# Decode attention: whole key pages on 128 partitions, maps combined in rows, values by indirect transfers

### Which function is being tuned?

```python
def _diff_weights(s, lam):
    p = jax.nn.softmax(s, axis=-1)
    return p[:, :, 0] - lam * p[:, :, 1]

def _attn_sample(q, k_new, v_new, k_past, v_past, lam):
    Sd = q.shape[1]
    P = k_past.shape[1]
    scale = QK_DIM ** -0.5
    s_past = jnp.einsum('bqhmd,bkhmd->bhmqk', q, k_past).astype(F32) * scale
    s_new = jnp.einsum('bqhmd,bkhmd->bhmqk', q, k_new).astype(F32) * scale
    causal = jnp.tril(jnp.ones((Sd, Sd), dtype=bool))
    s_new = jnp.where(causal, s_new, -jnp.inf)
    w = _diff_weights(jnp.concatenate([s_past, s_new], axis=-1), lam)
    return (jnp.einsum('bhqk,bkhv->bqhv', w[..., :P], v_past.astype(F32))
            + jnp.einsum('bhqk,bkhv->bqhv', w[..., P:], v_new.astype(F32)))

# in the layer
q, k, v, xl, gl = _split_proj(xs, w_in[l])
k_past = cache_k[l, page_table].reshape(Bd, past, N_HEADS, 2, QK_DIM)
v_past = cache_v[l, page_table].reshape(Bd, past, N_HEADS, V_DIM)
o = _head_rmsnorm(_attn_sample(q, k, v, k_past, v_past, lam), subln_g[l], lam_init)
...
xs = _layer_norm(DEEPNORM_ALPHA * xs + _merge(o, y_lru, w_out[l]), ln1_g[l], ln1_b[l])
...
f = _hier_moe(tok, ...)   # 32 experts, all tokens of both groups
```

### What was edited?

A page of keys is now one transfer over 128 partitions: partition 32 q + r gets token 4 r + q of the page, 2 KB, so that a sequence has 8 key transfers. The queries are laid out block-diagonally over the four quadrants of 32 partitions, a quadrant and its 8 rows each, for one map at a time. So a row holds one quadrant's tokens, and the two maps lie side by side in it (in two banks) in place of in other rows. The row maximum and the sum are therefore taken over the four quarters with the matrix `same`, the exponential is two instructions with a bias each, and VectorE combines the maps in place (`ratio`) before the transposes: three blocks of 128 or less are transposed in place of five. The transposes now come behind the next sequence's scores in TensorE's order. The values come by two indirect transfers per sequence, where each partition gets one contiguous piece of 8 KB (four tokens); their row numbers are worked out by VectorE from the page table, once. The value products have 8 weight columns in place of 16, and as many matmuls as before.

```diff
-        def pages(*parts):
-            return [area(at + g * W, W) for at, n in parts for g in range(n)]
-
         kbufs = [area(at, NPG, W) for at in (A_WIN + NPG * W, A_V1, A_WIN, A_XL)]
-        vpages = [pages((A_QZ + NH * SEQ, 4), (A_K1, 4)), pages((A_V, 8)), pages((A_KN, 4), (A_VN, 4))]
+        vhalf = [[area(at, 4, W) for at in half] for half in ((A_QZ + NH * SEQ, A_K1), (A_V, A_V + 4 * W), (A_KN, A_VN))]
         assert 4 * W <= NH * T and A_QZ + NH * SEQ + 4 * W <= A_X
         ktnew = area(A_KTN, NH, TS)
         qrep = area(A_LN, 4, NB * NH * SD)
         qcur = [area(at, NH, 4, 32) for at in (A_BD + W, A_PT + 5 * P)]
-        pes = [area(A_QZ, 9 * 64), area(A_QZ + 576, 9 * 64)]
-        pT = area(A_PT, 5, P)
+        pes = [area(A_QZ + 576 * i, 2, 288) for i in range(2)]
+        pT = area(A_PT, 3, P)
...
-        coef = small(6)
-        swap, half01 = small(P), small(2)
+        rowmax, spread, least, sums, zinv, ratio = small(2), small(4, 2), small(2, 2), small(2, 2), small(2, 2), small(1)
+        same, quarter, quadrant = small(P), small(4), small(4)
+        vidx, rowno, rowi = small(2 * NB).bitcast(I32), small(1), small(1).bitcast(I32)
...
                 for g in range(NPG):
-                    page = ck[bass.ds(at[g] * PAGE, PAGE), :].rearrange("(j w r) c -> w r j c", j=2, w=2)
-                    for w in range(2):
-                        to = 64 * w + 32 * (g % 2)
-                        sp.dma_start(kbufs[KBUF[b]][to:to + 32, g // 2 * 2:g // 2 * 2 + 2, :], page[w]).then_inc(s_kin[KBUF[b]][g // 4], 16)
+                    page = ck[bass.ds(at[g] * PAGE, PAGE), :].rearrange("(r q) c -> q r c", q=4)
+                    sp.dma_start(kbufs[KBUF[b]][:, g, :], page).then_inc(s_kin[KBUF[b]][g // 4], 16)
...
-            cv = A["cache_v"][0].rearrange("n s h d -> (n s) (h d)")
+            cv = A["cache_v"][0].rearrange("n (r q) h d -> (n r) (q h d)", q=4)
             n_phys = A["cache_v"].shape[1]
 
             def values(b, ready):
-                at = [q.value_load(ptab[0:1, bass.ds(b * NPG + g, 1)], min_val=0, max_val=n_phys - 1) for g in range(NPG)]
                 ready()
-                for g_ in range(NPG):
-                    q.dma_start(vpages[b % 3][g_], cv[bass.ds(at[g_] * PAGE, PAGE), :]).then_inc(s_vin[b % 3], 16)
+                for j in range(2):
+                    q.indirect_dma_start(out=vhalf[b % 3][j].rearrange("p q c -> p (q c)"), out_offset=None, in_=cv,
+                                         in_offset=bass.IndirectOffsetOnAxis(ap=vidx[:, 2 * b + j:2 * b + j + 1], axis=0),
+                                         bounds_check=32 * n_phys - 1, oob_is_err=False).then_inc(s_vin[b % 3], 16)
...
-            q.wait_ge(s_pt, 16)
+            q.wait_ge(s_dc, 1)
             values(0, lambda: q.wait_ge(s_ends, 1))
...
-                for m in range(2):
-                    for a in range(2):
-                        g.tensor_scalar(qcur[b % 2][:, :, 2 * m:2 * m + 2, 16 * a + SD * m:16 * a + SD * m + SD].rearrange("p h c s -> p c h s"),
-                                        qrep[:, 2 * m:2 * m + 2, b * NH * SD:(b + 1) * NH * SD].rearrange("p c (h s) -> p c h s", s=SD),
-                                        half01[:, a:a + 1], None, ALU.mult).then_inc(s_qc, 1)
+                for r in range(4):
+                    g.tensor_scalar(qcur[b % 2][:, :, :, SD * r:SD * r + SD].rearrange("p h c s -> p c h s"),
+                                    qrep[:, :, b * NH * SD:(b + 1) * NH * SD].rearrange("p c (h s) -> p c h s", s=SD),
+                                    quadrant[:, r:r + 1], None, ALU.mult).then_inc(s_qc, 1)
...
             def sample_scores(b):
                 if b:
                     pe.wait_ge(s_exs, b)
-                for w in range(2):
+                for m in range(2):
+                    half = slice(64 * m, 64 * m + 64)
                     for h in range(NH):
-                        mm(ps[32 * h:32 * h + 32, w, 256:288], qd[:, b, h, :], ktnew[:, h, 32 * w:32 * w + 32], start=True, stop=True)
+                        mm(ps[32 * h:32 * h + 32, m, 256:288], qd[half, b, h, :], ktnew[half, h, b // 4 * 32:b // 4 * 32 + 32], start=True, stop=True)
                 pe.wait_ge(s_qc, 4 * b + 4)
                 pe.wait_ge(s_kt4, 4 * b + 4)
                 for c in range(4):
                     for h in range(NH):
-                        for w in range(2):
-                            half = slice(64 * w, 64 * w + 64)
-                            last = mm(ps[32 * h:32 * h + 32, w, 0:256], qcur[b % 2][half, h, c, :],
-                                      kbufs[KBUF[b]][half, :, h * P + 32 * c:h * P + 32 * c + 32], start=c == 0, stop=c == 3)
+                        at = h * P + 32 * c
+                        last = mm(ps[32 * h:32 * h + 32, c // 2, 0:256], qcur[b % 2][:, h, c, :], kbufs[KBUF[b]][:, :, at:at + 32],
+                                  start=c % 2 == 0, stop=c % 2 == 1)
                 last.then_inc(s_sc, 1)
 
             def swap_maxima(b):
                 pe.wait_ge(s_mxr, b + 1)
                 if b == 0:
                     pe.wait_ge(s_oc, NT - 1)
-                mm(ps[:, 6, 0:1], ident, coef[:, 4 + b % 2:5 + b % 2], start=True, stop=True)
-                mm(ps[:, 6, 1:2], swap, coef[:, 4 + b % 2:5 + b % 2], start=True, stop=True).then_inc(s_swp, 1)
+                mm(ps[:, 6, 0:8], same, spread.rearrange("p q m -> p (q m)"), start=True, stop=True).then_inc(s_swp, 1)
 
             def swap_sums(b):
                 pe.wait_ge(s_exs, b + 1)
-                mm(ps[:, 6, 4:5], ident, coef[:, 2 + b % 2:3 + b % 2], start=True, stop=False)
-                mm(ps[:, 6, 4:5], swap, coef[:, 2 + b % 2:3 + b % 2], start=False, stop=True).then_inc(s_swp, 1)
+                mm(ps[:, 6, 8:10], same, sums[:, b % 2, :], start=True, stop=True).then_inc(s_swp, 1)
 
             def probs_transpose(b):
-                u = b % 2
-                pe.wait_ge(s_exs, b + 1)
-                for c in range(4):
-                    last = tr(ps[:, 4, c * P:(c + 1) * P], pes[u][:, c * P:(c + 1) * P], ident)
+                u, at = b % 2, b // 4 * 32
+                pe.wait_ge(s_sch, 4 * b + 4)
+                for c in range(2):
+                    last = tr(ps[:, 4, c * P:(c + 1) * P], pes[u][:, 0, c * P:(c + 1) * P], ident)
                 last.then_inc(s_ptp, 1)
-                tr(ps[0:64, 5, 0:P], pes[u][:, 512:576], ident).then_inc(s_ptp, 1)
+                mm(ps[at:at + 32, 4, 2 * P:3 * P], pes[u][:, 0, 2 * P:2 * P + 32], ident, start=True, stop=True).then_inc(s_ptp, 1)
 
             def sample_values(b):
-                pe.wait_ge(s_vin[b % 3], 16 * NPG * (b // 3 + 1))
+                pe.wait_ge(s_vin[b % 3], 32 * (b // 3 + 1))
                 pe.wait_ge(s_pta, 2 * b + 2)
                 if b:
                     pe.wait_ge(s_oct, b)
                 else:
                     pe.wait_ge(s_oe, NT - 1)
-                for g in range(NPG):
-                    for h in range(NH):
-                        at = 32 * h + 16 * (g % 2)
-                        mm(ps[32 * h:32 * h + 16, 7, 0:P], pT[:, g // 2, at:at + 16], vpages[b % 3][g][:, h * P:(h + 1) * P], start=g == 0, stop=False)
+                for j in range(2):
+                    for r in range(4):
+                        for h in range(NH):
+                            at = 32 * h + SD * r
+                            mm(ps[32 * h:32 * h + SD, 7, 0:P], pT[:, j, at:at + SD], vhalf[b % 3][j][:, r, h * P:(h + 1) * P],
+                               start=j == 0 and r == 0, stop=False)
+                at = slice(b // 4 * 32, b // 4 * 32 + 32)
                 for h in range(NH):
-                    last = mm(ps[32 * h:32 * h + 16, 7, 0:P], pT[0:64, 4, 32 * h:32 * h + 16], vn[0:64, NT - 1, h * P:(h + 1) * P], start=False, stop=True)
+                    last = mm(ps[32 * h:32 * h + SD, 7, 0:P], pT[at, 2, 32 * h:32 * h + SD], vn[at, NT - 1, h * P:(h + 1) * P], start=False, stop=True)
                 last.then_inc(s_pvs, 1)
...
-                probs_transpose(b)
                 swap_sums(b)
                 if b:
                     combine(b - 1)
                     o_transpose(pe, NT - 2)
                 if b < NB - 1:
                     sample_scores(b + 1)
+                probs_transpose(b)
...
             def sample(b):
                 u = b % 2
                 act.wait_ge(s_mxs, b + 1)
-                a.activation(pes[u].rearrange("p (k r c) -> p r k c", r=2, c=32), ps[:, 0:2, 0:288].rearrange("p r (k c) -> p r k c", c=32), ACT.Exp,
-                             bias=coef[:, u:u + 1], accum_out=coef[:, 2 + u:3 + u]).then_inc(s_exs, 1)
-                act.wait_ge(s_ptp, 2 * b + 1)
+                for m in range(2):
+                    last = a.activation(pes[u][:, m, :], ps[:, m, 0:288], ACT.Exp, bias=least[:, u, m:m + 1], accum_out=sums[:, u, m:m + 1])
+                last.then_inc(s_exs, 1)
+                act.wait_ge(s_ptp, 2 * b + 2)
```

(90 more changed lines are left out.)

### Where does the old version spend its time?

The page is one execution under the profiler, slowest core; times in us unless marked ns, Lnnn a source line. Parts: engine busy times, 40 slices in busy tenths (PEclk is TensorE's granted clock), DMA queues, the critical chain, the costliest instruction groups (busy, mean ns, idle before and its releaser), DMA issues.

```text
span 711.7 us, 11555 instructions
## 1 busy us (share of the span) xinstructions
PE 598.0 (84%) x4204; PEld 382.5 (54%) x4204; DVE 276.2 (39%) x606; ACT 137.6 (19%) x292; POOL 121.9 (17%) x220
## 2 busy tenths in 40 slices
PE   6999999988995667799997969899898777778674
PEld 5777676455673454465554626566566444444331
DVE  1561269137456682552666551101111000000257
ACT  2000641143334140010100111111111111111122
POOL 6000000012107364330101002112121111111000
PEclk9999999998999598799999789999999999999987
DMA  9430303149009999990079997999999999999582
GB/s 257 169 119 0 119 0 117 46 160 282 3 1 289 309 298 336 295 286 3 10 297 421 422 386 291 417 414 415 416 416 416 415 416 416 416 417 405 208 304 103
DMA packets 58163, 186.99 MB, mean 263 GB/s; under 512 B 11667, under 2 KB 15763, under 8 KB 49410
## 3 DMA queue, kind: packets, MB, share of 16 engines
q1 hardware_dynamic: 44608, 151.96, 56.9%
q0 software_dynamic: 11328, 29.01, 12.2%
q10 hardware_dynamic: 2178, 5.38, 1.9%
HBM read 176.80 MB, written 18.42 MB: 274 GB/s over the span
## 4 chain that ended last, share of the span: by engine, by line
PE 54%; SPq 20%; DMA 10%; DVE 8%; issue 4%; ACT 3%; POOL 0%; POOLq 0%; DVEq 0%; ACTq 0%
PE ps L791 12%; SPq L433 7%; PE ps L987 7%; SPq L436 7%; PE ps L1128 6%; SPq L432 4%; PE ps L840 4%; PE ps L805 4%; DMA arena<-in_w_down_e_dram 4%; PE ps L1151 3%; DMA arena<-in_cache_k_dram 2%; PE ps L928 2%; DVE arena L1610 2%; PE ps L962 2%; ACT arena L1279 1%
## 5 line engine op out<-in xcount | busy, mean ns | idle before, releaser
L1128 PE MATMUL ps<-arena 128*64 128x256 f32 x1088 | 125.3, 387 | 17.9 <-DMA arena<-in_w_up_e_dram 17.1
L1128 PEld LDWEIGHTS ps<-arena 128*64 128x64 f32 x1088 | 89.6, 140 | 58.4 <-DMA arena<-in_w_up_e_dram 16.9
L1849 DVE TENSOR_TENSOR arena<-ps,arena 128x128 f32<-128x128 f32 x34 | 9.9, 291 | 206.4 <-ACT arena L1380 206.4
L791 PE MATMUL ps<-arena 128*128 128x288 f32 x352 | 85.9, 407 | 0.1
L1151 PE MATMUL ps<-arena 128*64 128x512 f32 x272 | 62.1, 597 | 23.1 <-DMA arena<-in_w_down_e_dram 10.9
L791 PEld LDWEIGHTS ps<-arena 128*128 128x128 f32 x352 | 66.8, 190 | 18.8 <-issue 0.5
L987 PE MATMUL ps<-arena 128*128 128x512 f32 x128 | 58.3, 601 | 0.0
L1151 PEld LDWEIGHTS ps<-arena 128*64 128x64 f32 x272 | 21.5, 136 | 52.8 <-issue 52.8
L691 POOL DMA_INDIRECT y_rows<-arena x17 | 17.2, 1012 | 173.9 <-ACT arena L1387 157.4
L576 POOL DMA_DIRECT2D arena<-in_cache_v_dram x64 | 34.9, 545 | 70.5 <-PE ps L964 35.7
L1610 DVE STREAM_TRANSPOSE arena<-arena 128x512 f32<-128x512 f32 x64 | 40.3, 680 | 12.6 <-DMA arena<-in_cache_k_dram 12.3
(11 more groups left out here) (341 smaller groups left out, 750.2 us busy)
## 6 DMA issues: line engine op xcount, KB each, us to landing
arena<-in_w_gate_e_dram SPq DMA_DIRECT2D x34, 1024.0 KB, 15.4
arena<-in_w_up_e_dram SPq DMA_DIRECT2D x34, 1024.0 KB, 23.8
arena<-in_w_down_e_dram SPq DMA_DIRECT2D x34, 1024.0 KB, 25.1
arena<-in_cache_k_dram SPq DMA_DIRECT2D x128, 128.0 KB, 4.9
arena<-in_cache_v_dram POOLq DMA_DIRECT2D x64, 256.0 KB, 7.1
arena<-in_w_in_dram SPq DMA_DIRECT2D x4, 2048.0 KB, 8.1
arena<-in_w_out_dram SPq DMA_DIRECT2D x2, 2048.0 KB, 16.5
x_rows<-arena ACTq DMA_DIRECT2D x8, 512.0 KB, 10.0
```

The lines of the kernel that those rows point to most:

```text
L791: last = mm(ps[:, b + h, 0:HALF], win[n % 2][:, k, m * P:(m + 1) * P], xT[:, k, h * HALF:(h + 1) * HALF], start=k == 0, stop=k == KD - 1)
L1128: last = mm(ps[fh * 64:fh * 64 + 64, u, 0:256], xTm[:, k, u * CAP:(u + 1) * CAP], gu[:, :, k, fh * P:(fh + 1) * P], start=k == 0, stop=k = ...
```

### How fast was the old version?

| | us |
|---|---|
| median of 3 runs | 711.9 |
| lowest and highest | 707.27, 714.79 |
| profiled execution | 713.39 |
| its span in the profile | 711.7 |
| PE busy | 598.0 (84%) |
| DVE busy | 276.2 (39%) |
| ACT busy | 137.6 (19%) |
| POOL busy | 121.9 (17%) |
| TensorE granted clock, mean | 0.947 |
| bytes moved by DMA | 186.99 MB |

### Faster or slower?

The kernel now needs 10.8% more time.

| | before | after |
|---|---|---|
| median | 713.35 us (707.27 to 715.53, 4 runs) | 789.31 us (787.92 to 790.38, 4 runs) |
| ratio, 95% interval | | 1.1079 [1.1005, 1.1153] |
| span of the profiled run | 711.7 us | 788.2 us |
| first load of expert weights issued at | 361.3 us | 439.4 us |
| from there to the end of the span | 350.4 us | 348.8 us |

The account below looks back on a forecast made before the run. The prediction took decode attention to be bound first by its transfers, then by TensorE. It summed -9 us (key wait), -2 (TensorE) and +2 (VectorE) to -9 us, forecasting 703 us, range 696 to 713.

Parts of the forecast that it names:

- Keys and values come today as rows of 2 KB. Keys stay so: Decode attention's loads: key transfers keep 2 KB rows while values become 8 KB pieces; no cost was counted for keys.
- The sum: Whole kernel: -9 us from the key wait, -2 on TensorE, +2 on VectorE, or -9 us.
- The strongest way to the other side: Decode attention: indirect transfers no faster than 2 KB rows, or late, and VectorE's longer chain sets the pace; 715 us.
- Values in pieces of 8 KB take 8 to 10 us off the wait: Value loads: pieces move at 416 GB/s, not 293, so the 17.69 us wait for keys shrinks by 8 to 10 us.
- Fewer transposes and smaller exchange matmuls: TensorE in decode attention: transposes five to three, one-column exchange matmuls halved; 0.5 us a sequence, 2 us over four.
- Scores and value products cost the same: TensorE in decode attention: scores have half the matmuls with twice the rows each, value products equal counts; no change.
- VectorE gets 0.8 us more a sequence: VectorE's chain: spreading the maxima and combining 288 columns add about 0.8 us a sequence, about 2 us returned.
- All that follows moves with the end of the decode attention: After the decode attention: as TensorE is full behind the key wait, all later starts, first expert weights included, move with it.

### Why was the prediction wrong?

**The main cause.** The change gave each key page one transfer whose source starts with a dimension of 4 steps, and only 4 of the 16 DMA engines carried it. Where only keys were on the way, the DMA share was 0.26 at 102 GB/s. VectorE's key transposes stood idle 104.3 us for keys where it had been 12.3, and the first expert weights were issued 78.1 us later. With rows 16 apart in place of 4, so that the source starts with 16 steps, and with the same 2 KB rows, partitions and transfer count, the kernel took 706.97 us and not 789.31; with rows 8 apart it took 732.8 us (one run) at a share of one half and about 205 GB/s. (In both, keys stand beside the values of other tokens; the work is the same.) With the rows 4 apart as they were, but each page in four transfers whose sources start with 32 steps, the engines were full at 301 GB/s, and the kernel took 739.93 us. So neither the distance of the rows nor the whole page over 128 partitions is the cause. The Trainium skill, page "DMA: Bandwidth & Descriptors", section "Why a DMA increments its semaphore by 16 and not by 1", has the rule: a DMA uses the largest number of engines, up to 16, that divides the slowest dimension of both its sides. By that, 4 source steps and 128 partitions give 4 engines, 8 steps give 8 and 16 steps all 16; the measured shares of 0.26, about one half and 1.01 to 1.03 agree.

Point by point:

- *"Keys and values come today as rows of 2 KB. Keys stay so", and so the keys cost as before.* This step failed. The row's size was kept, but the shape of the transfer was not: before, a transfer had 32 steps on both sides. The sum had no term for the keys, and waiting for them is what moved the end of the decode attention by 78.1 us. I costed bytes and row size and never asked over how many engines a transfer is split.
- *The strongest way to the other side* was put on slow indirect value transfers and a longer VectorE chain, at 715 us, a loss of 3 us. The loss came through the keys, and was 76 us. The indirect value transfers did not hold the kernel up: with them and with each key page read in its own order (called "pages in order" here; keys stand beside the values of other tokens in it), the kernel took 698.96 us and issued the first expert weights at 348.8 us, 12.5 us earlier than before.
- *Values in pieces of 8 KB take 8 to 10 us off the wait, because rows of 2 KB hold the engines at 293 GB/s.* The wait grew to 104.3 us through the keys, so this gain could not show in the kernel after; with rows 16 apart the idle time for keys was 9.2 us and not 12.3, and with pages in order there was none. The premise fell. With pages in order the 8 KB pieces moved at some 367 GB/s for the engines' time that they had (3.33 MB in 45.3% of 20 us), and not at the 416 of the expert weights. In the changed kernel with pages of keys and values both read in their own order, rows of 2 KB moved at 385 GB/s from 266 to 286 us, and the stage ended at 348.8 us with 2 KB rows as with 8 KB pieces. From 286 us on TensorE was full in both, so that faster values could have gained nothing there. What was slow is 2 KB rows in other shapes: values laid over 32 partitions, four rows to each, moved with the keys at 261 to 271 GB/s, and the kernel took 721.69 us where it took 698.96 with pieces, the keys being in page order in both. What the pieces are worth is therefore 0 us of the stage's end or 22.7 us of the kernel's time, by what they replace; against the keys as the kernel before loads them they were not measured by themselves.
- *Fewer transposes and smaller exchange matmuls (those that bring the row maxima and sums of several rows together) save TensorE 0.5 us a sequence.* It saved 0.36: where TensorE is full, one sequence takes 13.09 us before (from the start of one sequence's scores to that of the next, 312.88 to 325.97 us) and 12.73 us (299.87 to 312.60) with pages in order. The exchange matmuls did shrink, from 0.68 to 0.24 us a sequence. The transposes did not. Before, five blocks take 0.55 us of the chain:

```profile
311.48 0.44 PE ps L948 x4
311.92 0.11 PE ps L950
```

  and three blocks take 0.71 us with pages in order. The last block is now a matmul with the identity matrix (`mm` in place of `tr` in the diff), which runs as two instructions and takes 0.34 us where the transpose took 0.11. The other two take 0.37 us where four took 0.44; why, no run shows:

```profile
301.74 0.37 PE ps L942 x2
302.10 0.34 PE ps L944 x2
```

- *Scores and value products cost the same.* Right: 1.89 and 1.87 us a sequence before, 1.86 and 1.86 with pages in order.
- *VectorE gets 0.8 us more a sequence.* Right in size: 0.17 us for spreading the maxima, 0.22 us and not 0.17 for the ratio, and 0.52 us for combining 288 columns, 0.74 together. It did not set the pace in the kernel after, which waited for keys.
- *All that follows moves with the end of the decode attention.* Right: from the first expert load to the end it took 350.4 us before, 348.8 after, 347.8 with rows 16 apart and 349.0 with pages in order.

A second cost may have come on top of the first. TensorE waited for keys again and again, and its granted clock stood at the lower level more often. One stretch of the kernel before and one of the kernel after, from 226 us to the first expert load:

```profile
226.00:361.00 135.00, 108.23 (x1457) 67.06 (x1457) 76.93 (x166) 20.82 (x40) 43.44 (x82) 0.87 0.73 222
```

```profile
226.00:439.00 213.00, 116.33 (x1160) 63.66 (x1161) 81.56 (x181) 21.11 (x56) 35.26 (x46) 0.75 0.44 145
```

The mean, which lies between the two levels of 0.5 and 1.0 (1.2 and 2.4 GHz), fell from 0.87 to 0.75, and TensorE's busy time rose by 8.1 us although it had fewer instructions. The kernel with pages in order has the same matmuls as the kernel after, and TensorE hardly waits in it. From 226 us to shortly before its first expert load they took some 13 us less, at a mean of 0.90:

```profile
226.00:348.00 122.00, 102.53 (x1143) 57.72 (x1144) 79.43 (x176) 20.62 (x55) 34.59 (x41) 0.90 0.64 235
```

I can't say how much of that lies on the path.

Open: why 2 KB rows in page order move faster than rows that are dealt apart. Between pages in order (698.96 us) and rows 16 apart (706.97 us) the partitions written are the same and only the order of reading differs, so for the keys it is that order; what makes it cost time, no run shows. For the values over 32 partitions, order and partitions changed together, and no run separates them.

### What carries over to other kernels?

Before you merge or reshape a transfer, look at the outermost dimension on both sides: a source that starts with 4 steps ran on a quarter of the DMA engines at 102 GB/s, though each transfer was 256 KB in rows of 2 KB. In a profile this shows as a DMA share that stands at a fixed fraction (0.26, one half) while consumers wait for data, and as long issues on the queue that sends it (2.3 us for a page; with 16 source steps the same transfer was issued in 0.54). Price a transfer's rate from a stretch with the same shape, not from one with the same row size.

### What did the hardware show that I had not expected?

- Four engines alone moved 102 GB/s, 25 GB/s each, if the share of 0.26 is four engines; with all 16 full each moved 18 to 19 (293 GB/s in all in the kernel before, 301 with each key page in four transfers). So a quarter of the engines cost a factor of 2.9, not 4.
- Issuing a key transfer held SyncE up for 2285 ns by the median, and once for 12.0 us, while earlier ones were still on the way through few engines. With rows 16 apart the same transfer held it up for 540 ns by the median, and the kernel before's, of half the size, for 317. The output weights behind them in the same queue came late too: their transfer took 25.7 us to land by the median and not 16.5, and the second was issued at 300 us, not at 256.
- Rows of 2 KB reached 385 GB/s when keys and values were both read page by page, not far below the 416 GB/s of the expert weights, and 261 GB/s when each of 32 partitions got four of them.
